# Last normalisation: token sums as a column instead of rows, and who scales the chunks

**Profiler page.** How to read it: one execution, slowest core, us unless ns; L and a number is a source line. 1 busy time by engine, 2 the same in 40 slices (tenths; PEclk the granted TensorE clock), 3 DMA queues, 4 the chain that set the end, 5 groups by cost and what they waited for, 6 DMA issues and landing times.

```text
span 966.6 us, 20895 instructions
## 1 busy us (share of the span) xinstructions
PE 934.3 (97%) x7618; PEld 910.7 (94%) x7618; DVE 649.6 (67%) x1133; ACT 526.6 (54%) x847; POOL 314.7 (33%) x134
## 2 busy tenths in 40 slices
PE   8899999999998999999999999999999999999993
PEld 7789999999997999999999999989999999999993
DVE  6998676665456776676666555797557877765376
ACT  6345665555444555575555544556557766654443
POOL 3343343444410001334443441000224434444552
PEclk9899999999999999999999999999999999999997
DMA  7535865567542533375556754344335655665421
GB/s 245 184 110 196 229 221 192 183 201 251 183 146 87 171 135 119 123 234 186 186 175 195 233 182 135 125 155 141 107 106 180 194 187 185 188 218 192 159 81 45
DMA packets 46329, 163.52 MB, mean 169 GB/s; under 512 B 5010, under 2 KB 9746, under 8 KB 46277
## 3 DMA queue, kind: packets, MB, share of 16 engines
q1 hardware_dynamic: 41704, 158.19, 49.6%
q10 hardware_dynamic: 4573, 4.62, 1.8%
HBM read 161.71 MB, written 3.44 MB: 171 GB/s over the span
## 4 chain that ended last, share of the span: by engine, by line
PE 80%; DVE 8%; issue 6%; ACT 3%; POOL 1%; DMA 1%; SPq 0%; DVEq 0%; POOLq 0%; ACTq 0%
PE psum L1243 25%; PE psum L1244 24%; PE psum L1245 24%; POOL wl L434 1%; DVE h L1218 1%; PE psum L1415 1%; DMA raw<-in_even_in 1%; DVE wl L785 1%; ACT wh L480 1%; DVE work L882 1%; PE psum L1392 1%; DVE xs L801 1%; PE psum L1384 1%; PE psum L1356 1%; ACT xs L502 0%
## 5 line engine op out<-in xcount | busy, mean ns | idle before, releaser
L434 POOL TENSOR_TENSOR wl<-raw,wh 128x1024 fp32r<-128x1024 f32 (+2 forms) x113 | 297.3, 2631 | 614.9 <-ACT wh L480 614.8
L1243 PE MATMUL psum<-xs,wh 128*128 128x256 f32 x1632 | 467.8, 287 | 6.9 <-DVE wl L785 4.2
L1244 PE MATMUL psum<-xs,wh 128*128 128x256 f32 x1632 | 462.9, 284 | 0.0
L1245 PE MATMUL psum<-xs,wl 128*128 128x256 f32 x1632 | 462.8, 284 | 0.0
L480 ACT ACTIVATE wh<-raw 128x1024 fp32r<-128x1024 f32 (+2 forms) x270 | 301.2, 1119 | 264.6 <-PE psum L1245 252.8
L1243 PEld LDWEIGHTS psum<-xs,wh 128*128 128x128 f32 x1632 | 314.4, 193 | 13.7 <-DVE wl L785 5.4
L1244 PEld LDWEIGHTS psum<-xs,wh 128*128 128x128 f32 x1632 | 314.4, 193 | 0.2
L1245 PEld LDWEIGHTS psum<-xs,wl 128*128 128x128 f32 x1632 | 314.3, 193 | 0.0
L785 DVE TENSOR_TENSOR wl<-raw,wh 128x1024 fp32r<-128x1024 f32 (+1 forms) x157 | 203.9, 1301 | 99.4 <-ACT wh L480 99.0
L1243 PE MATMUL psum<-ys,wh 128*128 128x256 f32 x672 | 191.8, 285 | 0.0
L1244 PE MATMUL psum<-ys,wh 128*128 128x256 f32 x672 | 190.7, 284 | 0.0
(11 more groups left out here) (195 smaller groups left out, 708.6 us busy)
## 6 DMA issues: line engine op xcount, KB each, us to landing
raw<-in_up SPq DMA_DIRECT2D x132, 512.0 KB, 3.8
raw<-in_down SPq DMA_DIRECT2D x48, 704.0 KB, 4.3
raw<-in_qkv SPq DMA_DIRECT2D x48, 512.0 KB, 3.3
raw<-in_even_in SPq DMA_DIRECT2D x16, 512.0 KB, 4.2
raw<-in_out SPq DMA_DIRECT2D x16, 512.0 KB, 3.2
raw<-in_ple SPq DMA_DIRECT2D x8, 640.0 KB, 3.9
raw<-in_even_out SPq DMA_DIRECT2D x8, 512.0 KB, 3.3
toeplitz_dram<-table_dram ACTq DMA_DIRECT2D x1, 2048.0 KB
```

The costliest lines, as they stand in the source:

```text
L434: nc.gpsimd.tensor_tensor(low, raw[:, s, 0:tiles * P], high.bitcast(f32), ALU.subtract)\
L1243: nc.tensor.matmul(bank, high_w[:, w], high, start=first, stop=False)
L1244: nc.tensor.matmul(bank, high_w[:, w], low, start=False, stop=False)
L1245: done = nc.tensor.matmul(bank, low_w[:, w], high, start=False, stop=last)
```

**Timings so far.**

| what | before |
|---|---|
| three runs, median (lowest to highest) | 968.26 us (967.33 to 969.67) |
| the profiled execution: its own time, and its span | 968.35 us, 966.6 us |
| busy share of the span: TensorE, VectorE, ScalarE, GpSimd | 97%, 67%, 54%, 33% |
| granted TensorE clock, 940 to 950 us / 955 to 958 us | 1.00 / 0.50 |
| last addition into `h` (L1218) begins | 955.36 us |
| last scaling by VectorE (L1224) begins, takes | 962.79 us, 0.41 us |
| the four stores (L410) are issued at | 960.31, 962.03, 963.23, 963.60 us |

**Task.**

```python
        xn = rmsnorm_2(h, g_ple[i])
        h = h + jax.nn.sigmoid(xn @ w_ple_gate[i]) * (p[i] @ w_ple_proj[i])
    return rmsnorm_2(h, g_final)

def rmsnorm_2(x, g):
    xf = x.astype(jnp.float32)
    y = xf * lax.rsqrt(jnp.mean(xf * xf, axis=-1, keepdims=True) + EPS)
    return (y * g.astype(jnp.float32)).astype(x.dtype)
```

**Modification.** The last square is made by VectorE instead of ScalarE, and ScalarE loads the table for the root ahead of it. TensorE takes the sums with the squares as the stationary operand and one column of ones moving, so that tokens lie on the partitions, in two columns of 128. Root and reciprocal work on 128x2 values. A second pair of matmuls, with each column of reciprocals broadcast as the stationary operand and the identity moving, spreads them to 128x256 in PSUM. VectorE then scales all eight chunks from there, GpSimd none, and the stores go out in four transfers of two chunks each.

```diff
-POOL_OUT = 3
+STORE = 2
+        last_stat, last_rows = psum[:, 4, SEQ:SEQ + 2], psum[:, 5, SEQ:2 * SEQ]
...
 # SyncE
-            stores = [(POOL_OUT, POOL_OUT + 1)] + [(m, m + 2) for m in range(POOL_OUT + 1, DC, 2)]
-            for first, end in stores:
-                sp.wait_ge(out_ready, end - POOL_OUT)
-                store(first, end)
-            sp.wait_ge(pool_out_ready, POOL_OUT)
-            store(0, POOL_OUT)
-            sp.wait_ge(stored, 16 * (len(stores) + 1))
+            for first in range(0, DC, STORE):
+                sp.wait_ge(out_ready, first + STORE)
+                store(first, first + STORE)
+            sp.wait_ge(stored, 16 * (DC // STORE))
...
 # GpSimd
-            pool.wait_ge(gained, POOL_OUT)
-            pool.wait_ge(last_scale, 1)
-            for m in range(POOL_OUT):
-                nc.gpsimd.tensor_tensor(h[:, m, :], h[:, m, :], rstd[:, :], ALU.mult).then_inc(pool_out_ready, 1)
...
 # ScalarE, in the loop over the chunks
-                    act.wait_ge(h_final, m + 1)
-                    wait_square(7, m)
-                    square_chunk(7, m, m % 2)
                     if m == DC - 1:
-                        norm_root(7)
+                        nc.scalar.preload_act_table(ACT.Sqrt)
+                        act.wait_ge(square_ready, DC * 8)
+                    else:
+                        act.wait_ge(h_final, m + 1)
+                        wait_square(7, m)
+                        square_chunk(7, m, m % 2)
                     nc.scalar.activation(h[:, m, :], h[:, m, :], ACT.Identity, scale=column("final", m)).then_inc(gained, 1)
+            act.wait_ge(stat_ready, 8)
+            nc.scalar.activation(last_root[:, :], last_stat, ACT.Sqrt, bias=eps[:, :], scale=1.0 / D).then_inc(last_rooted, 1)
...
 # VectorE, behind that loop
-            dve.wait_ge(root_ready, 8)
-            nc.vector.reciprocal(rstd[:, :], root).then_inc(last_scale, 1)
-            dve.wait_ge(last_scale, 1)
-            for m in range(POOL_OUT, DC):
+            dve.wait_ge(h_final, DC)
+            dve.wait_ge(square_used, DC * 8 - 1)
+            nc.vector.tensor_tensor(squares(7, 1)[:, 0, :], h[:, DC - 1, :], h[:, DC - 1, :], ALU.mult).then_inc(square_ready, 1)
+            dve.wait_ge(last_rooted, 1)
+            nc.vector.reciprocal(last_rstd[:, :], last_root[:, :]).then_inc(last_scale, 1)
+            dve.wait_ge(last_spread, 1)
+            for m in range(DC):
                 dve.wait_ge(gained, m + 1)
-                nc.vector.tensor_tensor(h[:, m, :], h[:, m, :], rstd[:, :], ALU.mult).then_inc(out_ready, 1)
+                nc.vector.tensor_tensor(h[:, m, :], h[:, m, :], last_rows, ALU.mult).then_inc(out_ready, 1)
...
 # TensorE
             pe.wait_ge(square_used, DC * 8 - 1)
-            pe.wait_ge(bank_read, total * RING)
-            nc.tensor.matmul(stat, ones[:, :], acc[:, :], start=True, stop=False)
+            for b in range(2):
+                nc.tensor.matmul(last_stat[:, b:b + 1], acc[:, b * P:(b + 1) * P], ones[:, 0:1], start=b == 0, stop=False,
+                                 skip_group_check=True)
             pe.wait_ge(square_ready, DC * 8)
-            nc.tensor.matmul(stat, ones[:, :], squares(7, (DC - 1) % 2)[:, 0, :], start=False, stop=True).then_inc(stat_ready, 1)
+            for b in range(2):
+                last = nc.tensor.matmul(last_stat[:, b:b + 1], squares(7, 1)[:, 0, b * P:(b + 1) * P], ones[:, 0:1], start=False, stop=True,
+                                        skip_group_check=True)
+            last.then_inc(stat_ready, 1)
+            pe.wait_ge(last_scale, 1)
+            for b in range(2):
+                last = nc.tensor.matmul(last_rows[:, b * P:(b + 1) * P], last_rstd[:, b:b + 1].to_broadcast([P, P]), ident[:, :],
+                                        start=True, stop=True)
+            last.then_inc(last_spread, 1)
```

More of the change, by code:

```diff
@@ L171, in build_program @@
         eps = sb("eps", [P, 1])
+        last_root = sb("last_root", [P, 2])
+        last_rstd = sb("last_rstd", [P, 2])
         PAD = 16
@@ L314, in build_program @@
         gained = sem("gained")
+        last_rooted = sem("last_rooted")
         last_scale = sem("last_scale")
+        last_spread = sem("last_spread")
         out_ready = sem("out_ready")
-        pool_out_ready = sem("pool_out_ready")
         stored = sem("stored")
```

**After the run.** About level: a run takes 0.26% less time than it did.

| what | before | after |
|---|---|---|
| median of 13 runs each (lowest to highest) | 967.33 us (964.97 to 969.67) | 965.14 us (960.59 to 966.05) |
| ratio after to before, 95% interval | | 0.9974 (0.9962 to 0.9987) |
| the profiled execution: its time, its span | 968.35, 966.6 us | 965.58, 963.9 us |

The kernel is faster by 0.26%, which is 2.5 us (1.3 to 3.7) of 967.33; the two medians lie 2.19 us apart, inside that interval. The forecast was a gain of 1.36 us, and its range ended at 965.8 us, above the measured 965.14.

What follows compares the result with a forecast made beforehand. The prediction took the serial chain behind the last addition into h, then the stores, to set the end. Gains of 0.4 us through the scaling and 0.9 in the stores took 1.3 off 968.26: 966.9 us, range 965.8 to 967.9.

Steps and rivals of the forecast that it cites:

- The scaling: Third tail step: eight scalings by VectorE alone take about 3.5 us, ending near 962.8, cutting the gain to 0.4 us.
- The sums: First tail step: four float32 matmul passes take about 1.27 us, the root still begins near 957.55, no gain.
- Root, reciprocal and spreading: Second tail step: root and reciprocal save about 1.85 us, spreading puts back about 1.35; a gain of 0.5.
- The stores: Fourth tail step: one 256 KB transfer ends the kernel in 2.1 us, the earlier one took 2.6; saves about 0.9.
- The base: Starting point of the sum: a 968.26 us median for the kernel before, from which 1.3 us was taken off.

**Why the prediction was wrong.**

The direction was right, the size was not. The forecast put the gain at 1.3 to 1.36 us, most likely within 0.2%; measured were 2.5 us (1.3 to 3.7), and the tail of the trace, from the last addition into `h` to the end of the span, shows 2.17. Its steps one by one:

- **The scaling: the step that failed.** The forecast gave eight scalings by VectorE 8 x 0.435 = 3.5 us, a little more than the 3.34 us that five had taken beside GpSimd. They took 2.74 us, so a loss of about 0.15 was forecast and a gain of 0.60 came. The term was priced by the duration of one instruction. But these scalings don't depend on each other, and each began before the one ahead had ended: eight of 412 ns each fit into 2.74 us, about 0.33 us apart. What the forecast had noted rightly is that GpSimd slowed VectorE in the kernel before: the last of the five took 0.41 us alone, while three of the others took about 0.94 each. With VectorE scaling all eight chunks, from SBUF as before but with no GpSimd beside it, the scaling took 2.77 us, and the first five 1.77 us of that, against 3.34 beside GpSimd.
- **The sums.** The forecast let the root begin no earlier than before, with 1.27 us for four passes of a float32 matmul. They took 1.01, and the table load that had set the start of the root was out of the way: 0.22 us gained where none was forecast. With the last square put back on ScalarE and the load behind it, the sums were ready 0.24 us before the load had ended. The forecast's 0.3 us between two passes was the difference of two starts rounded to 0.1 us; in the timeline of the kernel before those passes begin at 42.34 and 42.58 us, 0.24 apart at the same granted clock of 0.50, which would have priced four at about 1.1 us (an estimate: three times 0.24 and one of 0.37).
- **Root, reciprocal and spreading.** Forecast a gain of 0.5 us, measured 0.52: the root and the reciprocal fell by 0.21 and 1.58 us, and the spreading put back 1.22 us and its handovers.
- **The stores.** Forecast 0.9 us, measured 0.83. With GpSimd's store alone moved ahead of VectorE's last one, 0.47 of it came; the other 0.36 is put down to the bytes still in the queue, which no run tested by itself. So the total was right, though the forecast took it to come from the order and the size of the last store alone.
- **The base.** The forecast subtracted from the median of three runs, 968.26 us; over 13 runs the kernel before stands at 967.33. That is 0.93 of the 1.76 us by which 966.9 missed 965.14; the tail's 0.87 (2.17 - 1.3) is, to rounding, the other part. With either of the two put right the range would have begun near 964.9; the base was chance, the scaling was not.

The main cause of the measured outcome: GpSimd no longer has a share of the scaling, so VectorE's scalings are not slowed by it and no store of 384 KB with that share ends the kernel. With that part alone (VectorE scaling all eight chunks from SBUF, four equal stores, root and reciprocal as before) the kernel took 0.9984 of the time before (0.9969 to 0.9999) and the tail lost 1.48 of the 2.17 us, 0.57 in the scaling and 0.90 behind it. The column form, which the change is named for, with the square and the table load that were moved for it, accounts for the other 0.69. This split is read from one trace of each kernel; the run times are too spread to confirm it.

The trace of the kernel before had shown both the slowdown beside GpSimd and how far apart two independent instructions start. In its last phase GpSimd's long subtraction ran beside a product and an addition of VectorE (timeline; start us, duration us):

```profile
944.29 2.92 POOL L434 TENSOR_TENSOR wl<-raw,wh 128x1280 fp32r<-128x1280 f32 x1 [2.37 <-ACT wh L480]
...
944.56 0.42 DVE L1215 TENSOR_TENSOR work<-psum,work 128x256 f32<-128x256 f32 x1 [1.45 <-ACT work L768]
...
945.02 2.48 DVE L1218 TENSOR_TENSOR h<-h,work 128x256 f32<-128x256 f32 x1
...
951.22 0.42 DVE L1218 TENSOR_TENSOR h<-h,work 128x256 f32<-128x256 f32 x1
951.56 0.42 DVE L824 TENSOR_TENSOR work<-psum,rstd 128x256 f32<-128x256 f32 x1
```

L1215 has one input in PSUM and took 0.42 us beside GpSimd. L1218 has both in SBUF and took 2.48 us: GpSimd ended at 947.21, VectorE at 947.50. With GpSimd idle, the same L1218 took 0.42, and L824, which doesn't need its result, began 0.34 us behind it, inside its duration. Both stand in these five lines.

The Trainium skill, "SBUF — State Buffer", section "Who interferes with whom", states that a VectorE instruction with two SBUF inputs contends with a GpSimd instruction that reads SBUF, and that one with at most one SBUF input does not, outside VectorE's two-port modes. This case agrees on both: five scalings with two SBUF inputs took 3.34 us beside GpSimd, and eight with one input in PSUM took 2.74 us beside three GpSimd multiplications.

**What to carry to other kernels.**

Before an engine's share is given to GpSimd, look in the trace for a VectorE instruction with both inputs in SBUF beside one with an input in PSUM; if the first stretches to about the end of GpSimd's, the split can cost more than it saves, as here, where VectorE scaled all eight chunks in 2.77 us and five chunks beside GpSimd in 3.34. Price a run of independent VectorE instructions by the distance of their starts, not by the duration of one. In a kernel whose runs spread by several microseconds, read a change at the end from an anchor close ahead of it, stretch by stretch.

**What the runs showed of the hardware.**

GpSimd loses in the contention too: its 128x256 multiplication of SBUF operands took 0.90 us beside VectorE instructions with two SBUF inputs and 0.73 us beside ones with a PSUM input. A float32 matmul over a single column is four weight loads and four passes for two blocks, 1.01 us at a granted clock of 0.50 (1.2 GHz), and with 128 columns instead of one 1.22 us; the weight loads took 0.93 us in both, so 128 times the columns cost only 0.21 us more. Work that is nearly the same in all kernels put the last addition anywhere between 952.40 and 955.36 us in six traces. The spread stands already in the first 45 us: the two-column matmul into the tile `lam` begins at 39.5 to 42.3 us. From about 310 us on it does not grow, as the rest up to the last addition takes 644.8 to 645.0 us in all six. What causes it in those first microseconds stays open.
